# A two-layer hybrid decoder on eight cores: order of ScalarE's work, filling units, conv relayout, ring slots and weight casts

### What is the reference?

```python
# x (16, 2048, 1024) f32, two layers; h @ w_in has 2048 + 1536 + 16 + 512 + 128 + 128 + 1024 columns
def hybrid_mixer(h, ...):
    z, xbc, dt, q, k, v, conf = _split(h @ w_in, IN_SPLITS)
    z_ssd, z_attn, z_conf = _split(z, (1024, 512, 512))
    xbc = silu(causal_depthwise_conv(xbc, conv_w, conv_b))            # 4 taps
    xs, Bs, Cs = _split(xbc, (1024, 256, 256))
    dtp = softplus(dt + dt_bias)
    y = ssd_chunked(xs, dtp, -exp(a_log), Bs, Cs) + d_skip * xs       # chunks of 128
    y_ssd = gated_group_rmsnorm(y, z_ssd, ssd_norm_w, 2)
    y_attn = swa_gqa_sinks(q, k, v, sinks) * silu(z_attn)             # window 128
    ca, cg = _split(conf, (512, 512))
    c = causal_depthwise_conv(ca * sigmoid(cg), dw_w, dw_b)           # 31 taps
    y_conf = silu(layernorm(c, ln_w, ln_b)) * silu(z_conf)
    return concatenate([y_ssd, y_attn, y_conf]) @ w_out
# in ssd_chunked, for every chunk and head:
    a_cs = cumsum(dt * A)
    L = exp(where(causal, a_cs[i] - a_cs[j], -inf))                   # the decays
    y_diag = ((C @ B.T) * L) @ (x * dt)
    state = exp(a_cs[-1]) * state + B.T @ (x * dt * exp(a_cs[-1] - a_cs))
# per layer: x = x + hybrid_mixer(rmsnorm(x, norm_w[i]), ...); a last rmsnorm after both
```

### Which lines change?

`act_S` runs both exponentials of a chunk's decays (`LT`) before the norm sums (`act_gs`), and before the filling unit that stood ahead of the first. The normalised copy (`dve_ys`) moves behind both halves of the masks, and for chunk 3 into the first attention block. The filling units have another order, with the depthwise units `c` two or more places behind their `x`. The scaling of the probabilities (`dve_P`) is done in halves, each two units ahead of the transposes that read it. The conv relayout of VectorE (`dve_rel`) stands in chunk 3 behind each half. `cvt` shares memory with `R`, and a sixth ring slot takes its place; a load goes to the slot that comes free first. In the first step six blocks go through the ring by a cast, and the others are cast within DRAM. The second layer's blocks are cast in quarters.

```diff
-NR = 5
+NR = 6
...
 FILL_S = [
     [["o0"], ["o1"], ["q0"], ["o2"], ["o3"], ["q1"]],
-    [["o4"], ["o5"], ["q2"], ["yt0", "o6"], ["o7"], ["q3"]],
-    [["cg0"], ["ca0"], ["cg1", "ca1"], ["yt1", "cg2"], ["ca2"], ["cg3", "ca3"]],
-    [["zc0"], ["zc1"], ["zc2", "zc3"], ["yt2", "za0"], ["za1"], ["za2", "za3"]],
+    [["o4"], ["o5"], ["q2"], ["o6"], ["o7"], ["yt0", "q3"]],
+    [["cg0"], ["ca0"], ["cg1", "ca1"], ["cg2"], ["ca2"], ["yt1", "cg3", "ca3"]],
+    [["zc0"], ["zc1"], ["zc2"], ["zc3"], ["za0"], ["yt2", "za1", "za2", "za3"]],
 ]
 
-PRE_A = ["cv0", "ht0", "ht1", "ht2", "ht3"]
+PRE_A = ["ht0", "ht1", "ht2", "ht3"]
 FILL_A = [
-    ["x0", "v0", "v1", "x1", "x2", "x3", "k0", "cv1", "c0", "c1", "pt0", "pt1", "yt3", "cv2"],
-    ["x4", "pv0", "x5", "x6", "cv3", "c2", "c3", "c4", "c5", "z0", "pt2", "pt3"],
-    ["x7", "pv1", "x8", "x9", "z1", "c6", "c7", "c8", "z2", "z3", "pt4", "pt5", "lr0"],
-    ["x10", "pv2", "x11", "ct0", "ct1", "z4", "c9", "c10", "c11", "z5", "pt6", "pt7", "ct2", "ct3", "z6", "z7", "pv3"],
+    ["z0", "v0", "v1", "x0", "x1", "x2", "cv0", "k0", "c0", "x3", "c1", "pt0", "x4", "pt1", "yt3", "c2"],
+    ["x5", "pv0", "cv1", "c3", "x6", "cv2", "c4", "pt2", "x7", "c5", "pt3", "x8", "cv3", "c6"],
+    ["x9", "pv1", "x10", "c7", "z1", "c8", "pt4", "c9", "z2", "lr0", "pt5"],
+    ["x11", "pv2", "c10", "z3", "z4", "c11", "ct0", "ct1", "pt6", "z5", "ct2", "pt7", "ct3", "z6", "z7", "pv3"],
 ]
...
-        self.freed = {}
-        for g in range(NR, len(self.loads)):
-            self.freed.setdefault(self.last_unit[g - NR], []).append(g)
-
-        self.first = {g for g, (dn, b) in enumerate(self.loads) if dn == 0 and b[0] != "M"}
+        self.slot_of, self.follows, self.freed, held = [], [], {}, [None] * NR
+        for g in range(len(self.loads)):
+            s = min(range(NR), key=lambda i: -1 if held[i] is None else self.last_unit[held[i]])
+            self.slot_of.append(s)
+            self.follows.append(held[s])
+            if held[s] is not None:
+                self.freed.setdefault(self.last_unit[held[s]], []).append(g)
+            held[s] = g
+
+        self.first = {g for g in range(NR) if self.loads[g][1][0] != "M"}
+        self.casts0 = [b for g, (dn, b) in enumerate(self.loads) if dn == 0 and b[0] != "M" and g not in self.first]
...
         self.casts = [(self.steps[dn][1], b) for dn, b in self.loads if dn and dn % self.n_sc == 0]
+
+        self.group = {c: ("wg%d" % (i // 4), len(self.casts[i // 4 * 4:i // 4 * 4 + 4])) for i, c in enumerate(self.casts)}
...
+        self.cvt = V(self.R.bitcast(F32), [[512, 4], [1, 512]])
...
-        self.cvt = sb("cvt", [128, 4, 512], F32)
...
         self.taps = V(self.yT.bitcast(F32), [[1, 656]], 3072)
 
-        cvb = self.cvt.bitcast(BF16)
-        self.Mst = [V(cvb, [[1, 2048]]), V(cvb, [[1, 2048]], 2048), V(self.gza, [[1, 2048]]), V(self.gzc, [[1, 2048]]),
-                    self.R[:, 0, :], self.R[:, 1, :], self.LT, V(self.qT, [[1, 2048]]), V(self.cin, [[1, 2048]])]
+        self.Mst = [self.R[:, 0, :], self.R[:, 1, :], V(self.gza, [[1, 2048]]), V(self.gzc, [[1, 2048]]),
+                    self.LT, V(self.qT, [[1, 2048]]), V(self.h01, [[1, 2048]]), V(self.Pm, [[1, 2048]]), V(self.cin, [[1, 2048]])]
...
     def kept(self, e, l, b):
 
-        self.wait_ge(e, "wc%d_%d" % (l, WBLK[b]), 32 if l == self.layers[0] and b in ("M0", "M1", "M2", "M3") else 16)
+        if l == self.layers[0]:
+            self.wait_ge(e, "wc%d_%d" % (l, WBLK[b]), 32 if b in ("M0", "M1", "M2", "M3") else 16)
+        else:
+            name, members = self.group[(l, b)]
+            self.wait_ge(e, name, 64 * members)
...
     def ring_free(self, e, g):
 
-        if g >= NR:
-            self.wait_ge(e, "fu", self.last_unit[g - NR] + 1)
-            if g - NR in self.first:
-                self.kept(e, self.layers[0], self.loads[g - NR][1])
+        f = self.follows[g]
+        if f is not None:
+            self.wait_ge(e, "fu", self.last_unit[f] + 1)
+            if f in self.first:
+                self.kept(e, self.layers[0], self.loads[f][1])
...
-    def pool_cast(self, pool, l, b):
-        pool.dma_start(out=self.wbf[l, WBLK[b]], in_=self.wpack[l, WBLK[b]]).then_inc(self.sem["wc%d_%d" % (l, WBLK[b])], 16)
-
-    def pool_first(self, pool, idx):
-
-        while self.todo and (self.todo[0] < NR or self.last_unit[self.todo[0] - NR] <= idx):
-            g = self.todo.pop(0)
-            self.ring_free(pool, g)
-            pool.dma_start(out=self.ring[g % NR], in_=self.wpack[self.layers[0], WBLK[self.loads[g][1]]]).then_inc(
-                self.sem["rca%d" % (g % NR)], 16)
+    def pool_cast(self, pool):
+
+        if self.step > 0 and self.later:
+            l, b, q = self.later.pop(0)
+            rows = slice(32 * q, 32 * q + 32)
+            pool.dma_start(out=self.wbf[l, WBLK[b]][rows], in_=self.wpack[l, WBLK[b]][rows]).then_inc(
+                self.sem[self.group[(l, b)][0]], 16)
...
     def pool_R(self, pool, n, p):
 
         self.wait_ge(pool, "cst", 5)
         self.wait_ge(pool, "lrs", self.at("lrs", n, 5))
         self.wait_ge(pool, "lt", self.at("lt", n - 1, 4 * p + 4))
-        self.kept(pool, self.layers[0], "M2")
+        self.wait_ge(pool, "cn", self.at("cn", n - 1, 4))
+        self.kept(pool, self.layers[0], "M0")
         self.then_inc(pool.tensor_tensor(out=V(self.R[:, p, 0:1], [[128, 16], [1, 128]]), in0=V(self.selm, [[1, 16], [0, 128]]),
                                          in1=V(self.aR[:, p * 128:p * 128 + 1], [[0, 16], [1, 128]]), op=ALU.mult), "R")
...
                 if u.kind == "x":
                     self.pool_xt(pool, dn, u.i)
                     self.pool_xh(pool, dn, u.i + 3)
-                self.pool_first(pool, u.idx)
+                    self.pool_cast(pool)
...
     def pool_program(self, pool):
         l0 = self.layers[0]
-        self.todo, later = sorted(self.first), list(self.casts)
+        self.later = [(l, b, q) for l, b in self.casts for q in range(4)]
 
         for name in ("xl0", "xl1", "x02", "x03", "dcm", "dpv%d" % l0):
             self.wait_ge(pool, name, 16)
-        self.pool_first(pool, -1)
+        for g in sorted(self.first):
+            pool.dma_start(out=self.ring[self.slot_of[g]], in_=self.wpack[l0, WBLK[self.loads[g][1]]]).then_inc(
+                self.sem["rca%d" % self.slot_of[g]], 16)
+        for b in self.casts0[:-4]:
+            pool.dma_start(out=self.wbf[l0, WBLK[b]], in_=self.wpack[l0, WBLK[b]]).then_inc(self.sem["wc%d_%d" % (l0, WBLK[b])], 16)
         self.wait_ge(pool, "ini", 8)
         for n in range(-1, self.N):
+            self.step = n
             if n >= 0:
                 for l in {self.steps[n][1]}:
                     self.wait_ge(pool, "dbv%d" % l, 16)
                 for j in range(NCH):
                     self.pool_S(pool, n, j)
-                    for p in range(6):
-                        for u in self.gaps[(n, "S", j, p)]:
-                            self.pool_first(pool, u.idx)
-                    if n > 0 and later:
-                        self.pool_cast(pool, *later.pop(0))
+                    if n == 0:
+                        b = self.casts0[j - 4]
+                        pool.dma_start(out=self.wbf[l0, WBLK[b]], in_=self.wpack[l0, WBLK[b]]).then_inc(
+                            self.sem["wc%d_%d" % (l0, WBLK[b])], 16)
+                    self.pool_cast(pool)
+            if n + 1 < self.N and self.steps[n + 1][1] != l0:
+                while self.later:
+                    self.pool_cast(pool)
             self.pool_A(pool, n)
-            if n == self.N - 1 or (n + 1 < self.N and self.steps[n + 1][1] != l0):
...
@@ -634,12 +651,13 @@
             elif k == "z":
                 s3 = V(self.wslot(pe, dn, "Z%d" % (i // 4)), [[512, 8], [1, 512]])
                 j = i % 4
+                self.wait_ge(pe, "hT", self.at("hT", dn, j + 1))
                 for kc in range(8):
                     m = pe.matmul(ps[:, bank, :], lhsT=hT[:, kc, j * 128:(j + 1) * 128], rhs=s3[:, kc, :], start=(kc == 0),
                                   stop=(kc == 7))
             elif k == "v":
                 s3 = V(self.wslot(pe, dn, "kv"), [[512, 8], [1, 512]])
-                self.wait_ge(pe, "hT", self.at("hT", dn, 4))
+                self.wait_ge(pe, "hT", self.at("hT", dn, 2 * i + 2))
                 for t in range(2):
...
@@ -822,7 +840,7 @@
             self.wait_ge(act, "fu", u.idx + 1)
             if k == "q":
                 self.wait_ge(act, "sc", self.at("sc", dn, 0))
-                self.kept(act, self.layers[0], "M3")
+                self.kept(act, self.layers[0], "M2")
...
@@ -838,7 +856,7 @@
                 o = act.activation(out=self.sig, in_=pb, func=AF.Tanh, scale=0.5)
             elif k == "cv":
                 self.wait_ge(act, "cn", self.at("cn", dn, 0))
-                self.kept(act, self.layers[0], "M0")
+                self.wait_ge(act, "lt", self.at("lt", dn, 8))
```

(120 more changed lines are left out.)

2 lines of the change are left out of this document (removed).

### What did one profiled run look like?

One profiled execution on the slowest core, in us unless ns is written; L12 is line 12 of the kernel. 1 busy time (PEld: TensorE's weight loads), 2 busy tenths in 40 slices (PEclk: granted clock), 3 DMA queues, 4 the chain that ended last, 5 costly groups with the idle time before them and its releaser, 6 DMA issues.

```text
span 3342.7 us, 55153 instructions; the slowest of 8 cores (3306.8 to 3342.7 us)
## 1 busy us (share of the span) xinstructions
PE 2700.1 (81%) x17634; PEld 1421.9 (43%) x17920; DVE 2025.2 (61%) x3596; ACT 1475.6 (44%) x3201; POOL 465.3 (14%) x729
## 2 busy tenths in 40 slices
PE   5388788787887878888889888888888888788884
PEld 2144344443444434444444444444444444444442
DVE  6266465565656656566655666666666666666764
ACT  2144343453434444444443535445354454445442
POOL 1101101011020110201111020111102011020201
PEclk9699898999999989899999999899999999999997
DMA  9746844647446374533444434455444444454443
GB/s 202 163 163 160 208 152 136 160 148 187 152 141 179 132 196 152 164 127 140 157 138 164 144 138 155 146 182 175 164 168 168 146 165 174 165 189 151 171 161 130
DMA packets 104168, 535.74 MB, mean 160 GB/s; under 512 B 13328, under 2 KB 13456, under 8 KB 62352
## 3 DMA queue, kind: packets, MB, share of 16 engines
q1 hardware_dynamic: 85824, 443.06, 39.4%
q0 software_dynamic: 18064, 89.14, 11.5%
HBM read 498.60 MB, written 95.42 MB: 178 GB/s over the span
## 4 chain that ended last, share of the span: by engine, by line
PE 51%; DMA 14%; DVE 14%; ACT 11%; issue 8%; another core or an unknown queue 1%; POOL 1%; DVEq 0%; ACTq 0%; SPq 0%; POOLq 0%
PE ps L633 18%; PE ps L625 11%; PE ps L638 5%; DMA xl<-x 5%; DMA xr<-x 3%; PE ps L658 3%; DMA ring<-wbf 2%; PE ps L672 2%; DVE yT L1013 2%; DVE sm L1277 2%; DMA wbf<-ring 2%; ACT junk L872 2%; ACT junk L908 2%; PE ps L776 2%; ACT Pm L980 2%
## 5 line engine op out<-in xcount | busy, mean ns | idle before, releaser
L633 PE MATMUL ps<-hT,ring 128*128 128x512 bf16 x4127 | 1004.2, 392 | 52.7 <-DVE hT L1013 27.0
L633 PEld LDWEIGHTS ps<-hT,ring 128*128 128x128 bf16 x4224 | 418.4, 101 | 565.5 <-issue 132.4
L625 PE MATMUL ps<-ring,yT 128*128 128x512 bf16 x1986 | 459.1, 381 | 5.7 <-DVE yT L1013 1.4
L625 PEld LDWEIGHTS ps<-ring,yT 128*128 128x128 bf16 x2048 | 196.4, 98 | 229.4 <-issue 8.0
L1062 DVE CAST xbcin<-ps 128x512 bf16<-128x512 f32 x192 | 132.9, 692 | 264.3 <-PE ps L658 212.5
L638 PE MATMUL ps<-ring,hT 128*128 128x512 bf16 x993 | 265.9, 419 | 30.4 <-DVE xbcin L1062 24.0
L980 ACT ACTIVATE Pm<-ps,sm 128x256 bf16<-128x256 f32 x512 | 236.5, 483 | 106.8 <-DVE sm L1281 105.4
L755 PE MATMUL ps<-R,W 128*128 128x512 bf16 x225 | 81.7, 439 | 208.6 <-ACT LT L946 167.4
L535 POOL TENSOR_TENSOR S<-S,ea 128x1024 f32<-128x1024 f32 x64 | 126.8, 1982 | 854.5 <-ACT Sbf L919 631.0
L658 PE MATMUL ps<-xbcin,ring 128*128 128x512 bf16 x690 | 182.3, 401 | 57.1 <-DVE xbcin L1062 54.6
L1013 DVE TENSOR_TENSOR xdd<-xdt,LT 128x512 bf16<-128x512 bf16 x128 | 119.5, 933 | 157.9 <-ACT LT L946 157.9
(11 more groups left out here) (179 smaller groups left out, 4335.8 us busy)
## 6 DMA issues: line engine op xcount, KB each, us to landing
ring<-wbf SPq DMA_DIRECT2D x289, 1024.0 KB, 6.2
xmid<-xr POOLq DMA_DIRECT2D x128, 256.0 KB, 3.7
xl<-xmid SPq DMA_DIRECT2D x64, 512.0 KB, 5.6
ring<-wbf SPq DMA_DIRECT2D x30, 768.0 KB, 4.8
wbf<-wpack POOLq DMA_DIRECT2D x22, 1024.0 KB, 15.6
xr<-x SPq DMA_DIRECT2D x64, 256.0 KB, 6.2
xr<-xmid SPq DMA_DIRECT2D x64, 256.0 KB, 6.4
y<-xl POOLq DMA_DIRECT2D x32, 512.0 KB, 3.5
```

Source lines behind the costliest of these rows:

```text
L625: m = pe.matmul(ps[:, bank, :], lhsT=yT[:, 8 * q + mi, cs], rhs=w3[:, mi, :], start=(q == 0 and mi == 0), stop=(q == 1 and mi == 7))
L633: m = pe.matmul(ps[:, bank, :], lhsT=s3[:, kc, c0:c0 + 128], rhs=hT[:, kc, :], start=(kc == 0), stop=(kc == 7))
```

### What were the times without the change?

| | before |
|---|---|
| time, median of 3 | 3334.06 us (3333.02 to 3335.84) |
| profiled execution: own time | 3343.7 us |
| its span, slowest core | 3342.7 us (cores 3306.8 to 3342.7) |
| TensorE matmuls busy | 2700.1 us, 81% |
| VectorE busy | 2025.2 us, 61% |
| ScalarE busy | 1475.6 us, 44% |
| GpSimd busy | 465.3 us, 14% |
| granted TensorE clock, mean | 0.926 |
| chain that ended last | PE 51%, DMA 14%, DVE 14%, ACT 11%, issue 8% |

### Faster or slower?

Run time went down by 7.3%.

| | before | after |
|---|---|---|
| time, median | 3334.38 us (3333.02 to 3335.84, 4 runs) | 3091.73 us (3086.41 to 3203.32, 4 runs) |
| ratio | | 0.9267, 95% interval 0.9247 to 0.9287 |
| profiled execution: its span | 3342.7 us | 3094.8 us |
| TensorE busy | 2700.1 us | 2642.1 us |
| TensorE not busy (span less busy) | 642.6 us | 452.7 us |

The kernel became 243 us faster. The slowest run after and some runs of the experiments fell in a disturbed state of the chip, in which one die or both are slower; ratios use undisturbed runs alone, and where a run has no interval both fastest times are given.

A forecast was written before the change was run, and what follows sets the result against it. The prediction took TensorE to bound the kernel, with its waits as what the change acts on: 260 us gross off, 110 us given back, so 3334 less 150 is 3184 us. It predicted 3185 us, range 3110 to 3275 us.

The forecast's parts named there:

- First term, the decays: Chunks 1 and 2: TensorE's 167.4 us wait for the decays' exponentials, behind norm sums and a filling unit, falls by 115 us.
- Second term, the probabilities: Transposes of the probabilities wait 92.3 us; scaled two units earlier they should wait half, 45 us off.
- Third term, the conformer's transposes: Conformer path: transposes wait 70.1 us for eviction of an x unit four places earlier; another unit there takes 50 us off.
- Fourth term, the depthwise units: Depthwise units wait 62.6 us for their own x; spacing them out takes 30 us off.
- Fifth term, R in the first step: First step: GpSimd's 39.6 us R wait hangs on a late weight store; asking for an earlier one takes 20 us off.
- What was given back: Later waits (norm copy, evictions behind the probabilities, final additions to the state) take back 110 us, as VectorE's work is unchanged.
- The ring and the quarter casts at nothing: Ring and quarter casts were priced at nothing, since TensorE hardly waits on ring loads after the first step.

### Why the direction was right and the size was not

The forecast was 3185 us, with 3110 to 3275 us as its range; the kernel took 3092 us. It took 260 us off TensorE's waits in five terms (decays 115, probabilities 45, conformer transposes 50, depthwise units 30, the wait for R in the first step 20), gave 110 us back, and rounded the rest. Its direction was right. It missed low because it took a microsecond of TensorE's waiting for a microsecond of time, left out two waits that the change also removed, and gave the ring and the casts no part.

**Main cause.** TensorE's idle time fell by 189.9 us (642.6 to 452.7) and its busy time by 58.0 us (2700.1 to 2642.1) for the same matmuls, together the 247.9 us by which the profiled spans differ. The matmul records of the trace before lack 286 of 17920, so its busy time is rather understated; then the part of the busy time is larger than 58 us and that of the idle time smaller. No single part of the change brings this. The new order of all the filling units is what the rest hangs on: with it put back alone, the kernel took 1.011 of the time before, and the whole gain was gone. Taken out alone, the new order in the attention blocks costs 0.034 (0.961 in place of 0.927) and the sixth ring slot 0.04 (0.966, with five blocks in place of six cast through the ring in the first step), both without an interval, ScalarE's order of the decays 0.030, the casts in quarters 0.010. Put in alone, the decays' order made the kernel 1.1% slower, because the transposes of the normalised copy then waited 151.1 us. With these transposes moved back too, it brought nothing (1.0013), because chunk 3 grew: in the second layer by 2.5 us a step, where the conv relayout stood 5.02 us in one piece ahead of what frees PSUM, and in the first layer by 10.3 us. With the relayout split as well, chunk 3 fell by 2.9 us in both layers and the kernel gained 1.3% (interval 0.6 to 2.0%); with quarter casts besides, the first layer's chunk 3 fell from 41.7 to 30.2 us and the gain was 2.4% (1.5 to 3.4%). The way from there to 7.3% is the attention blocks' order with the sixth slot, the first step's loads and VectorE's other moves; of these the halves of the probabilities and the later normalised copy of chunk 3 were not tried alone. The parts pay together, since each takes away the wait into which another's gain would go.

**First term, the decays (115 us).** The wait fell from 167.4 to 68.5 us, 98.9 us, and 28.8 us of what is left is one wait in the first step; in steps 1 to 15 alone it fell from 148.3 to 23.4 us. With the old order put back, the time rose by about 99 us. The mechanism was right and the size near. The place was not: the prediction had the wait in chunks 1 and 2, counted from 0, and of the 167.4 us chunk 2 had 89.3 us, chunk 3 65.8 us and chunk 1 4.6 us. Nor do all of its 4.9 us go: 1.2 us of them (2208.03 to 2209.22 us) are a small exponential and the copy of the state, which still run first. And a part moved to the masks behind the exponentials: TensorE waits 39.7 us for them in chunks 2 and 3, and 4.6 us when ScalarE's old order is put back. ScalarE's timeline after shows the exponential straight behind the copy, and the unit with its table load behind both exponentials (start us, us):

```profile
2219.96 1.04 ACT L937 CAST Sbf<-S 128x1024 bf16<-128x1024 f32 x1
2220.91 1.02 ACT L959 ACTIVATE LT<-ps 128x1024 bf16<-128x1024 f32 x1
2223.20 1.02 ACT L959 ACTIVATE LT<-ps 128x1024 bf16<-128x1024 f32 x1 [1.26 <-PE ps L775]
2224.12 0.62 ACT L926 ACTIVATE junk<-ybuf 128x512 bf16<-128x512 f32 x1
...
2226.05 1.28 ACT L856 ACT_TABLE_LOAD   x1
```

Of the filling unit that stood ahead of the decays, 1.28 us was the table load for its tanh, which itself took 0.60 us. The Trainium skill, "ScalarE: Activation LUTs", section "What ACT_TABLE_LOAD costs", gives about 1283 ns for it, and this trace agrees with 1.28 us. The page adds a drain of about 1380 ns to every switch to a different set; here the load starts 0.02 us after the end of the instruction ahead (2225.83 plus 0.20 against 2226.05), so no such gap is seen at this place.

**Second term, the probabilities (45 us).** The wait fell from 92.3 to 70.7 us, 22 us, half of the estimate. In the first attention block it fell from 19.0 to 5.7 us, in the last one only from 65.0 to 56.0 us. There VectorE does the layer norm, in the second layer the final norm, the reductions and the scaling one behind the other. With the attention blocks' units alone put back in their old order, and the halves kept, the wait was 104.4 us: what went, went by the order of the units.

**Third term, the conformer's transposes (50 us).** Their wait for an x unit's eviction went from 70.1 us to nothing, and 14.1 us for another eviction stands in its place. But the wait moved: unit `z4` now stands four places behind x11 and waits for its eviction, as TensorE's timeline in the last attention block shows:

```profile
2153.28 3.57 PE L656 MATMUL ps<-ring,hT 128*128 128x512 bf16 x8 [5.17 <-DVE xbcin L1081]
```

That kind of wait went from 24.0 to 51.1 us. Net it is 70.1 + 24.0 - 14.1 - 51.1 = 29 us. In the last attention block VectorE's list sets when the x unit is evicted, and the new order only chose which unit waits for it.

**Fourth term, the depthwise units (30 us).** Their wait for their own x went from 62.6 to 1.5 us, and 10.2 us for another eviction came. On the other hand they now wait 46.4 us for ring loads, mostly in the first layer, behind the quarter casts. With whole casts this ring wait was 10.1 us.

**Fifth term, R in the first step (20 us).** 39.6 to 37.9 us: nothing. The step had the wrong cause. Before, GpSimd came late to R, because ahead of it in its list stood a load into the ring that waited for a block's write-back until 134.4 us; the weight store from R's own memory had landed at 99.8 us. After, GpSimd is free at 85.7 us, but this store lands at 128.1 us, beside five casts within DRAM issued near 20 us that landed between 84.0 and 126.5 us (GpSimd's timeline, before and then after):

```profile
134.90 0.53 POOL L483 DMA_DIRECT2D ring<-wpack  x1 [18.06 <-DMA wbf<-ring]
```

```profile
128.23 7.16 POOL L504 TENSOR_TENSOR R<-selm,xs_tm 128x2048 bf16<-128x2048 bf16 x2 [42.53 <-DMA wbf<-R]
```

The stretch before step 1 even grew by 19 us (316.9 to 336.3). The orders in the chunks and the quarter casts do not do that: put into the kernel before, they left it at 309 to 312 us, while every kernel with the new loads of the first step took 331 us or more. The new loads were not put back alone.

**What was given back (110 us).** The new waits add up to 27 (z units) + 46 (ring) + 22 (ybuf, 0.5 before) + 17 (the tanh unit's eviction) + 24 (evictions by ScalarE, 14.1 and 10.2) = 137 us. The size is near by luck. Of the kinds that the prediction named, the norm copy brought no wait, the additions to the state 22 us and evictions the rest, and the largest one, 46 us for the ring, is a term that it had at nothing.

**The step that failed** is the sum, 260 less 110 = 150 us, and in it what stood at nothing. The five terms took off 99 + 22 + 70 + 61 + 2 = 253 us and the new waits gave back 137 us, so that what was priced came to 117 us, less than forecast. What was not priced is the larger half: two other waits that went, the transposes of the next step's h behind the conv unit (29.4 us) and the wait for hT (27.0 us), together 56 us; 58 us of TensorE's busy time; and 17 us of smaller waits and short gaps, where the missing records have a part. That makes the 248 us.

The busy time hangs on the clock. Behind a long wait the granted clock was lower, and the next matmuls ran at half speed (1.2 in place of 2.4 GHz) for a while: in a chunk 2 a wait of 5.65 us was followed by matmuls of 1.01, 1.06 and 4.32 us that take 0.59, 0.59 and 3.62 us without it, 1.5 us more when their overlap is counted from start to start. That chunk took 26.3 us with 5.8 us idle before, and one after 22.1 us with 2.5 us idle: 4.2 us less, of which 3.3 us were idle time. Over the whole span the mean granted clock rose from 0.926 to 0.946; an estimate from these two and the 2700 us is 57 us less busy time, which agrees with the 58 us. That all of them come from the clock is argued and not shown by a run.

"The ring and the quarter casts at nothing" failed too. The argument had been that the old kernel hardly waits for ring loads (8.3 and 6.6 us). But with five slots the changed kernel ran 0.966 in place of 0.927 and waited 201 us for the ring, where a kernel with quarter casts, five slots in fixed turn and the old order of the attention blocks waited 44.5 us for it. So it is the new order that needs the sixth slot, as far as these two show. And the whole casts do not show as ring waits: they delayed the loads of the residual and of the next x. Four residual loads between 320 and 376 us took 20.2 us (median) before, 15.8 us in the changed kernel with whole casts and 8.3 us with quarters. VectorE waited 10.1 us for one such load in a chunk 1, and TensorE's wait was booked to the masks: 36.5 us in six waits, all in chunk 1 of the first layer, and none there after the change. In the first layer chunk 1 took 30.5 us before, in the second 22.4 us; after, both took 22.4 us.

### What carries over to other kernels?

Where several engines work fixed lists side by side, price an order by what stands next in the other lists: the reader of what is now made later, and the longest piece of work ahead of what frees a buffer. An order that brings nothing alone may be one of three that pay together, so a sum over waits should count the clock that each long wait takes with it, and compare equal stages of different layers, which shows transfers that no wait names.

### What did the runs show of the hardware?

- After 5.65 us without work, two pairs of 512-column matmuls and sixteen more held the next group off for 5.81 us (2212.18 to 2217.99), against 4.31 us after a wait of 0.68 us (2222.08 to 2226.39). The granted clock over the chunk was 0.94 against 1.00. In the last attention block eight such matmuls took 3.57 us behind a wait of 5.17 us, where 1.89 us is usual. That block's granted clock was 0.84 before and 0.78 after the change, so the clock was not won back there.
- A 1 MB cast within DRAM took 15.6 us from issue to landing (median), one of 256 KB 7.2 us. The change moved the late loads as well as shortening them: over the whole run the residual loads of 256 KB took 6.2 us before and 10.5 us after (medians), although those of steps 1 to 6 issued in chunk 0 fell from 19.1 to 9.8 us; those issued in the attention blocks took 5.9 us before and take 16.9 us beside the quarters.
- Sixteen VectorE copies of 32 partitions by 512 elements, which move only a quarter of the partitions each, took 5.02 us.
